# PEER layer on one core: weights per four rows, queries between V products, routing in four parts, gathers in turns of four

### What is the reference?

```python
def peer_ffn(x, w_query, sub_keys, u, v):
    b, s, dm = x.shape
    xt = x.reshape(b * s // PEER_CHUNK, PEER_CHUNK, dm)

    def chunk(xc):
        q = (xc @ w_query).reshape(PEER_CHUNK, PEER_HEADS, 2, PEER_D_HALF)
        sc = jnp.einsum('chpd,hpnd->chpn', q, sub_keys).astype(jnp.float32)
        s1, i1 = lax.top_k(sc[:, :, 0], PEER_TOPK)
        s2, i2 = lax.top_k(sc[:, :, 1], PEER_TOPK)
        ...
        best, pos = lax.top_k(cand, PEER_TOPK)
        experts = jnp.take_along_axis(cand_idx, pos, axis=-1)
        g = jax.nn.softmax(best, axis=-1)
        u_sel = u[experts]
        v_sel = v[experts]
        h = jax.nn.gelu(jnp.einsum('cd,chkd->chk', xc, u_sel), approximate=False)
        act = (h.astype(jnp.float32) * g).astype(v_sel.dtype)
        return jnp.einsum('chk,chkd->cd', act, v_sel)

    return lax.map(chunk, xt).reshape(b, s, dm)

def reference(x, norm1_g, w_in, ...):
    ...
        x = x + jnp.concatenate([moba_out, diff_out], axis=-1) @ w_out[l]
        x = x + peer_ffn(rms_norm(x, norm2_g[l]), peer_w_query[l], peer_sub_keys[l], peer_u[l], peer_v[l])
    return x
```

### What does the change do?

A group is now four pairs (64 groups, eight to a head). GELU, gate product and diagonals go by groups; the gate product of group g is issued after the dot products of group g+1. GpSimd issues four U gathers of group g and then four V gathers of group g-2. The rings have 10 and 8 buffers in place of 8 and 6. The routing of head i+1 is cut into four parts, one after each of the groups 1 to 4 of head i. Only the queries and key scores of heads 0 and 1 come before the V products; those of head i+2 stand between the V products of head i (each half of a head's queries in two parts of four products). In the head of the program the query product of head 0's second half now goes before the key scores of its first half. The tensors `sk_nat`, `logits` and `probsT` move to other addresses (left out of the diff).

```diff
--- before.py
+++ after.py
@@ -54,12 +54,17 @@
 QK_TENSOR = [2, 3, 0, 1]
 INSTANCES = MOBA_HEADS + 2 * DIFF_HEADS
 MIXES = MOBA_HEADS + DIFF_HEADS
-U_RING = 8
-V_RING = 6
+U_RING = 10
+V_RING = 8
 DIAG_RING = 8
+GROUP = 4
+LAG = 8
+QUERY_EVAC = 7
+SCORES_EVAC = 12
 PAIRS = HALVES * TOPK
 GATHERS = PEER_HEADS * PAIRS
-UNITS = PEER_HEADS * HALVES
+GROUPS = GATHERS // GROUP
+HEAD_GROUPS = PAIRS // GROUP
 G1, G2, GQK, GSUB = 0, 8, 16, 20
 N_GAINS = 21
 
...
@@ -251,6 +256,11 @@
         v_used = sem("v_used")
         y_ready = [sem(f"y_ready{h}") for h in range(HALVES)]
 
+        def place(n):
+
+            i, pair = divmod(n, PAIRS)
+            return i, *divmod(pair, TOPK)
+
         def need(eng, s, value):
 
             if not isinstance(value, int) or value > 0:
@@ -371,14 +381,15 @@
                                         bass.IndirectOffsetOnAxis(ap=expert[:, i, h, s:s + 1], axis=0))\
                     .then_inc(v_landed[n % V_RING], 16)
 
-            for u in range(UNITS + 1):
-                if u < UNITS and u % HALVES == 0:
-                    pool.wait_ge(expert_ready, u // HALVES + 1)
-                for s in range(TOPK):
-                    if u < UNITS:
-                        gather_u(u * TOPK + s)
-                    if u:
-                        gather_v((u - 1) * TOPK + s)
+            for g in range(GROUPS + LAG // GROUP):
+                if g < GROUPS:
+                    if g % HEAD_GROUPS == 0:
+                        pool.wait_ge(expert_ready, g // HEAD_GROUPS + 1)
+                    for n in range(g * GROUP, (g + 1) * GROUP):
+                        gather_u(n)
+                if g * GROUP >= LAG:
+                    for n in range(g * GROUP - LAG, (g + 1) * GROUP - LAG):
+                        gather_v(n)
 
         @block.scalar
         def _(act):
@@ -574,41 +585,49 @@
                     act.wait_ge(scores_done, hp - 1)
                 act.activation(qT[:, hp % 2, :], ps[2 + hp % 2][:, 0:SEQ], ACT.Copy).then_inc(query_ready, 1)
 
-            for hp in range(HP):
+            for hp in range(4):
                 query_evac(hp)
-                if hp == 0:
+                if hp == 1:
                     scores_evac(0)
-                elif hp > 1:
-                    scores_evac(hp - 1)
-            scores_evac(HP - 1)
+                    scores_evac(1)
+            scores_evac(2)
+            scores_evac(3)
 
             def gate_exp(i):
 
                 act.wait_ge(gexp_in, i + 1)
                 act.activation(gexp[:, :, i, :], gexp[:, :, i, :], ACT.Exp).then_inc(gexp_done, 1)
 
-            def gelu(u):
-
-                i, h = divmod(u, HALVES)
-                act.wait_ge(u_used, (u + 1) * TOPK)
-                act.activation(h_gelu[:, i, h, :], h_dot[:, i, h, :], ACT.Gelu).then_inc(gelu_done, 1)
+            def gelu(g):
+
+                i, h, s = place(g * GROUP)
+                act.wait_ge(u_used, (g + 1) * GROUP)
+                act.activation(h_gelu[:, i, h, s:s + GROUP], h_dot[:, i, h, s:s + GROUP], ACT.Gelu).then_inc(gelu_done, 1)
 
             def diagonal(n):
 
-                i, pair = divmod(n, PAIRS)
-                h, s = divmod(pair, TOPK)
+                i, h, s = place(n)
                 need(act, v_used, n - DIAG_RING + 1)
                 act.activation(diag[:, n % DIAG_RING, :], ident[:, :], ACT.Copy, scale=act_w[:, i, h, s:s + 1])\
                    .then_inc(diag_ready, 1)
 
             gate_exp(0)
-            for u in range(UNITS):
-                gelu(u)
-                act.wait_ge(act_ready, u + 1)
-                for n in range(u * TOPK, (u + 1) * TOPK):
-                    diagonal(n)
-                if u % HALVES == 0 and u // HALVES + 1 < PEER_HEADS:
-                    gate_exp(u // HALVES + 1)
+            for g in range(GROUPS + 1):
+                if g < GROUPS:
+                    gelu(g)
+                if g:
+                    act.wait_ge(act_ready, g)
+                    for n in range((g - 1) * GROUP, g * GROUP):
+                        diagonal(n)
+                        i, at = divmod(n, PAIRS)
+                        if i + 2 < PEER_HEADS:
+                            if at in (QUERY_EVAC, QUERY_EVAC + 4):
+                                query_evac(2 * (i + 2) + (at - QUERY_EVAC) // 4)
+                            if at in (SCORES_EVAC, SCORES_EVAC + 4):
+                                scores_evac(2 * (i + 2) + (at - SCORES_EVAC) // 4)
+                i, at = divmod(g, HEAD_GROUPS)
+                if at == 6 and i + 1 < PEER_HEADS:
+                    gate_exp(i + 1)
 
             act.wait_ge(v_used, GATHERS - TOPK)
             for c in range(2):
@@ -885,47 +904,55 @@
                 dve.scalar_tensor_tensor(expert[:, i, :, :].rearrange("p h s -> p s h"), first, float(N_KEYS), second,
                                          ALU.mult, ALU.add).then_inc(expert_ready, 1)
 
-            def route(i):
-
-                top_keys(2 * i)
-                values_at, last = top_keys(2 * i + 1)
-                last = top_candidates(i, values_at)
-                dve.wait_ge(dve_step, last)
-                experts(i)
-                dve.tensor_tensor(gexp[:, :, i, :], best[:, :, i, :], best[:, :, i, 0:1].to_broadcast([P, HALVES, TOPK]),
-                                  ALU.subtract).then_inc(gexp_in, 1)
-
-            def dots(u):
-
-                i, h = divmod(u, HALVES)
-                for s in range(TOPK):
-                    n = u * TOPK + s
+            values_at, positions_at = [0] * HP, [0] * PEER_HEADS
+
+            def route(i, part):
+
+                if part < 2:
+                    values_at[2 * i + part] = top_keys(2 * i + part)[0]
+                elif part == 2:
+                    positions_at[i] = top_candidates(i, values_at[2 * i + 1])
+                else:
+                    dve.wait_ge(dve_step, positions_at[i])
+                    experts(i)
+                    dve.tensor_tensor(gexp[:, :, i, :], best[:, :, i, :], best[:, :, i, 0:1].to_broadcast([P, HALVES, TOPK]),
+                                      ALU.subtract).then_inc(gexp_in, 1)
+
+            def dots(g):
+
+                for n in range(g * GROUP, (g + 1) * GROUP):
+                    i, h, s = place(n)
                     dve.wait_ge(u_landed[n % U_RING], 16 * (n // U_RING + 1))
                     dve.tensor_tensor_reduce(out=u_rows[:, n % U_RING, :], in0=u_rows[:, n % U_RING, :], in1=xg[:, h, :],
                                              scale=1.0, scalar=0.0, op0=ALU.mult, op1=ALU.add,
                                              accum_out=h_dot[:, i, h, s:s + 1])\
                        .then_inc(u_used, 1)
 
-            def weights(u):
-
-                i, h = divmod(u, HALVES)
-                if h == 0:
+            def weights(g):
+
+                i, h, s = place(g * GROUP)
+                if g % HEAD_GROUPS == 0:
                     dve.wait_ge(gexp_done, i + 1)
                     link(dve.tensor_reduce(gsum[:, 0, i, :], gexp[:, :, i, :], AX.X, ALU.add))
                     link(dve.reciprocal(gsum[:, 1, i, :], gsum[:, 0, i, :]))
                     link(dve.tensor_tensor(gate[:, i % 2, :, :], gexp[:, :, i, :],
                                            gsum[:, 1, i, :].unsqueeze(2).to_broadcast([P, HALVES, TOPK]), ALU.mult))
-                dve.wait_ge(gelu_done, u + 1)
-                dve.tensor_tensor(act_w[:, i, h, :], h_gelu[:, i, h, :], gate[:, i % 2, h, :], ALU.mult).then_inc(act_ready, 1)
+                dve.wait_ge(gelu_done, g + 1)
+                dve.tensor_tensor(act_w[:, i, h, s:s + GROUP], h_gelu[:, i, h, s:s + GROUP],
+                                  gate[:, i % 2, h, s:s + GROUP], ALU.mult).then_inc(act_ready, 1)
 
             dve.wait_ge(iota_ready, 1)
-            route(0)
+            for part in range(4):
+                route(0, part)
             dve.wait_ge(xg_ready, HALVES)
-            for u in range(UNITS):
-                dots(u)
-                weights(u)
-                if u % HALVES == 0 and u // HALVES + 1 < PEER_HEADS:
-                    route(u // HALVES + 1)
+            for g in range(GROUPS):
+                dots(g)
+                if g:
+                    weights(g - 1)
+                i, at = divmod(g, HEAD_GROUPS)
+                if 1 <= at <= 4 and i + 1 < PEER_HEADS:
+                    route(i + 1, at - 1)
+            weights(GROUPS - 1)
 
             dve.wait_ge(v_used, GATHERS)
             dve.tensor_copy(y_rows[:, 1, 0:COLS], ps[6][:, :]).then_inc(y_ready[1], 1)
@@ -1144,38 +1171,59 @@
                              start=True, stop=True)
                 ins.then_inc(scores_done, 1)
 
-            for hp in range(HP):
+            def query(hp, ks):
+
                 c = hp % 2
                 j = PROJ_CHUNKS + 4 + hp // 2
-                if c == 0:
-                    pe.wait_ge(w_loaded[j % W_LOADS], 16 * (j // W_LOADS + 1))
-                if hp >= 2:
```

(73 more changed lines are left out.)

### What did one profiled run look like?

How to read it: one execution, slowest core, us unless ns; L and a number is a source line. 1 busy time by engine, 2 the same in 40 slices (tenths; PEclk the granted TensorE clock), 3 DMA queues, 4 the chain that set the end, 5 groups by cost and what they waited for, 6 DMA issues and landing times.

```text
span 900.1 us, 6762 instructions
## 1 busy us (share of the span) xinstructions
PE 701.9 (78%) x2005; PEld 338.8 (38%) x2005; DVE 499.7 (56%) x1224; ACT 222.0 (25%) x504; POOL 564.0 (63%) x535
## 2 busy tenths in 40 slices
PE   5999998997777667776767677777676777777788
PEld 4877787884222222222222222222222222222233
DVE  5577724654644754485449444944493559444420
ACT  6568742123110111021202120212021202111111
POOL 6001000573777777777777777777787777777762
PEclk9999999998799999999999999999999999999999
DMA  8744221795799999999999999999999999999996
GB/s 324 265 163 152 88 67 48 252 399 226 226 389 381 386 355 410 409 409 350 381 380 384 340 409 410 384 361 374 382 357 361 409 410 379 388 409 410 409 378 222
DMA packets 91974, 297.88 MB, mean 331 GB/s; under 512 B 8721, under 2 KB 17058, under 8 KB 91938
## 3 DMA queue, kind: packets, MB, share of 16 engines
q0 software_dynamic: 73728, 268.47, 77.7%
q1 hardware_dynamic: 18210, 28.98, 9.5%
HBM read 296.36 MB, written 1.05 MB: 330 GB/s over the span
## 4 chain that ended last, share of the span: by engine, by line
POOL 33%; PE 27%; DMA 20%; issue 12%; DVE 5%; ACT 2%; SPq 0%; DVEq 0%
DMA v_rows<-in_peer_v_dram,expert 19%; POOL u_rows L361 17%; POOL v_rows L370 16%; PE bank L1175 10%; PE bank L1157 6%; PE bank L957 5%; PE bank L1015 1%; PE bank L1143 1%; DVE w_lo L644 1%; DMA u_rows<-in_peer_u_dram,expert 1%; DVE t_nmax L674 1%; DVE logits L671 1%; DMA x_sb<-in_x_dram 0%; PE bank L942 0%; ACT diag L601 0%
## 5 line engine op out<-in xcount | busy, mean ns | idle before, releaser
L1175 PE MATMUL bank<-v_rows,diag 128*128 128x512 f32 x1024 | 506.9, 623 | 178.7 <-DMA v_rows<-in_peer_v_dram,expert 163.4
L904 DVE CUSTOM_DVE_ANT_0 u_rows<-u_rows,xg 128x1024 f32<-128x1024 f32 x256 | 310.4, 1226 | 283.7 <-DMA u_rows<-in_peer_u_dram,expert 283.4
L1175 PEld LDWEIGHTS bank<-v_rows,diag 128*128 128x128 f32 x1024 | 179.6, 193 | 505.4 <-issue 328.5
L361 POOL DMA_INDIRECT u_rows<-in_peer_u_dram,expert x256 | 269.3, 1052 | 105.1 <-issue 77.5
L370 POOL DMA_INDIRECT v_rows<-in_peer_v_dram,expert x256 | 274.7, 1073 | 94.9 <-issue 53.9
L601 ACT ACTIVATE diag<-ident,act_w 128x128 f32<-128x128 f32 x256 | 90.5, 394 | 273.3 <-PE bank L1175 267.4
L594 ACT ACTIVATE h_gelu<-h_dot 128x16 f32<-128x16 f32 x16 | 3.4, 216 | 282.0 <-DVE h_dot L904 282.0
L1157 PE MATMUL bank<-featT,w_raw 128*128 128x256 f32 x256 | 58.0, 380 | 0.7 <-ACT featT L563 0.4
L1157 PEld LDWEIGHTS bank<-featT,w_raw 128*128 128x128 f32 x256 | 47.4, 190 | 7.0 <-issue 1.3
L279 POOL TENSOR_TENSOR normed<-qk_raw,t_qk_rs 128x512 f32<-128x512 f32 x4 | 4.1, 1043 | 67.8 <-DVE t_qk_rs L740 67.8
L957 PE MATMUL bank<-w_hi,xn_hi 128*128 128x512 f32 x112 | 45.5, 406 | 0.2 <-DVE xn_lo L767 0.2
(11 more groups left out here) (149 smaller groups left out, 407.1 us busy)
## 6 DMA issues: line engine op xcount, KB each, us to landing
w_raw<-in_w_in_dram SPq DMA_DIRECT2D x12, 1024.0 KB, 8.4
w_raw<-in_peer_w_query_dram SPq DMA_DIRECT2D x8, 1024.0 KB, 5.4
w_raw<-in_w_out_dram SPq DMA_DIRECT2D x4, 1024.0 KB, 5.2
u_rows<-in_peer_u_dram,expert POOLq DMA_INDIRECT x256, 6.6
v_rows<-in_peer_v_dram,expert POOLq DMA_INDIRECT x256, 6.6
x_sb<-in_x_dram SPq DMA_DIRECT2D x2, 512.0 KB, 3.7
out_dram<-y_rows SPq DMA_DIRECT2D x2, 512.0 KB, 4.6
g_row<-in_norm_g_dram SPq DMA_DIRECT2D x1, 512.0 KB, 13.4
```

The costliest lines, as they stand in the source:

```text
L361: pool.indirect_dma_start(u_rows[:, n % U_RING, :], None, peer_u[0], bass.IndirectOffsetOnAxis(ap=expert[:, i, h, s:s + 1], axis=0))\
L904: dve.tensor_tensor_reduce(out=u_rows[:, n % U_RING, :], in0=u_rows[:, n % U_RING, :], in1=xg[:, h, :], scale=1.0, scalar=0.0, op0=ALU.mul ...
L1175: ins = mm(ps[4 + 2 * h + c][:, :], diag[:, n % DIAG_RING, :], v_rows[:, n % V_RING, c * COLS:(c + 1) * COLS], start=False, stop=True, ski ...
```

### How fast was the old version?

| | value |
|---|---|
| time, median of 3 runs | 911.74 us (909.52 to 918.73) |
| span of the profiled execution | 900.1 us |
| PE busy | 701.9 us (78%) |
| DVE busy | 499.7 us (56%) |
| POOL busy | 564.0 us (63%) |
| ACT busy | 222.0 us (25%) |
| L1157 PE, query products, x256 | 58.0 us busy, 380 ns each |
| L1175 PE, V products, x1024 | 506.9 us busy, 623 ns each |
| L904 DVE, dot products, x256 | 310.4 us busy, 1226 ns each |
| DVE, wait for `u_rows` transfers ahead of L904 | 283.4 us |
| PE, wait for `v_rows` transfers ahead of L1175 | 163.4 us |

### Did it help?

New time over old: 0.938, so faster.

The kernel after takes 855.83 us (854.93 to 858.84, 4 runs) against 911.46 us before (909.52 to 918.73): ratio 0.938, 95% interval 0.932 to 0.943. The profiled execution after took 858.84 us with a span of 856.0 us.

A forecast was written before the change was run, and what follows sets the result against it. Gather transfers were taken to bound the PEER part: start 169.4, transfers 656, query weights 7, tail 9.5 and remaining stalls 12 give a span of 854 us. Adding 11.6 us from span to time gives 866 us, range 852 to 892.

The forecast's parts named there:

- The transfers bound the stage at 409 GB/s, and stalls lose some 68 us.: PEER stage: gathers carry 268.47 MB, at least 656 us at 409 GB/s; they end near 890 us instead of 822.
- The V products' wait for all queries loses about 18 us at the start.: Between 200 and 240 us: a V gather waits 11 us for TensorE, which does all queries first; 18 us lost.
- Later the rate sags because VectorE routes a head in one piece and no U buffer comes free; parts and deeper rings mend it.: After the start: rate sags to 368 GB/s, losing 10 us in a hundred; shorter routing parts and deeper rings remove this.
- The 58.0 us of query products move into TensorE's waits.: TensorE in the PEER part: query products fit into its 163.4 us of waits for V rows, off the path.
- The first gather comes 3.6 us later.: Stage start: first gather delayed by one query half, 58.0/16 = 3.6 us, from 165.8 to 169.4 us.
- Span 854 us.: Whole kernel: start 169.4, transfers 656, query weights 7, tail after last transfer 9.5, remaining stalls 12 us.
- Plus 11.6 us from span to time.: Whole kernel: time exceeds span by 11.6 us before the change; added to the span of 854 to give 866 us.
- The rival, 64 turns of the chain at 1 us each, 930 us.: Dot-to-V-product chain runs 64 times instead of 16; 1 us stall each gives 930 us; slower by over 1%: chance 0.03.

### Why the prediction came out right, and which steps of it failed

GpSimd issues 512 gathers one after another, each fetching 128 rows of 4 KB, in turn for U and for V; VectorE takes a dot product of each U row. The main cause of the measured 55.6 us (911.46 to 855.83): GpSimd's gathers are no longer held so long by VectorE's dot products, and the hole in the transfers at the start is gone. In the kernel before, replacing the dot product of two SBUF inputs by a sum of one input of the same length, with order and buffers kept, gives 864.64 us, a ratio of 0.944 to the kernel before: some 47 to 51 us are what the collisions cost. Undoing one part of the change at a time shows what each does in the kernel after: U and V gathers one by one, 886.88 us (+31.1); routing in one piece, 869.81 us (+14.0); all queries ahead of the V products, 869.14 us (+13.3). These sum to 58.4 us, close to the whole, though nothing makes such parts add up. By the ratios to the kernel before run beside them, 0.967, 0.949 and 0.950 against 0.938, the order is the same.

That the forecast of 866 us came within 10.2 us is in part luck. The later sag was put down to missing buffers, which were not missing; the part of the change that is worth most, the order of gathers, had no term; and 11.6 us were added that do not belong there.

- *The transfers bound the stage at 409 GB/s, and stalls lose some 68 us.* Right. The kernel after holds 407 to 410 GB/s from 240 us to 820 us, and with the sum in place of the dot there too, which takes its remaining collisions away, the rate there is the same.
- *The V products' wait for all queries loses about 18 us at the start.* Right in that all queries first is what stalls the start: with them put back there the rate from 200 to 220 us falls to 132 GB/s, and it costs 13.3 us. The way it stalls goes through ScalarE, whose gate exponential then comes behind its copies of all queries and scores: VectorE waited 14.16 us for it in the kernel before and 26.20 us with the queries put back, where a U gather then waited 15.99 us.
- *Later the rate sags because VectorE routes a head in one piece and no U buffer comes free; parts and deeper rings mend it.* This step failed. In the kernel before GpSimd waited for a U buffer once in the whole execution, 5.1 us near 227 us, and for V buffers 3.6 us in all between 290 and 880 us. The rate sagged because a gather that starts while a dot runs waits for its end (1.99 us at 402.88 us in place of 0.93); after a routing the piled-up dots run without a gap, and gather after gather was held; later ones still met a dot in its middle. The 67 gathers that met a dot with over 0.3 us left lost 41.3 us. With the sum for the dot, the same routing in one piece and the same 8 and 6 buffers ran at 409 GB/s. The routing in parts does help, 14.0 us: in one piece, with 10 and 8 buffers, no gather after the first waits over 0.5 us for a buffer, yet the gathers take 533.8 us of GpSimd in place of 510.7.
- *The order of gathers* had no term in the sum, though undoing it costs most, 31.1 us. In turns of four, U rows land 1.28 us apart and of 215 gathers that meet a dot 201 meet its last 0.3 us, 152 of these its last 0.1; one by one, they can meet any part of it (2.00, 1.45, 1.78 and 1.51 us in one stretch). Put alone into the kernel before, it gave 898.19 us, a ratio of 0.989 that is not clear of no change: the rate was 382 to 396 GB/s while routings in one piece went on, and 410 behind the last.
- *The 58.0 us of query products move into TensorE's waits.* Right; the rate is 407 to 410 GB/s while they run, and with all of them put back ahead of the V products it is no higher.
- *The first gather comes 3.6 us later.* Wrong in sign: it came 2.9 us earlier (162.82 against 165.76 us). In the kernel before VectorE waited twice for key scores (2.24 and 5.39 us), the second time for a score product behind another query product; now once, 4.95 us.
- *Span 854 us.* The profiled span is 856.0. The near match is two misses that cancel: the first gather came 6.6 us earlier than put in, and stalls, query weights and the end took 36.8 us beside the transfers in place of the 28.5 put in. How the 36.8 us divide was not measured. At the end the last eight V gathers wait for V products, up to 4.59 us.
- *Plus 11.6 us from span to time.* Mis-sized: in every execution with both numbers the time is 1.8 to 3.0 us over the span. The span of 900.1 us must then be that of a quicker execution than those that gave 911.74. Without it the forecast of 866 would have stood at 857.
- *The rival, 64 turns of the chain at 1 us each, 930 us.* It did not come: after the first, no gather waited over 0.9 us for a buffer up to 820 us.

The Trainium skill bears on the failed step. Its page "SBUF — State Buffer", section "Who interferes with whom", says that a VectorE instruction with two SBUF inputs contends with a GpSimd instruction that reads SBUF, and one with at most one input outside the two-port modes does not. The traces agree: gathers, which read their row numbers (`expert`) from SBUF, take up to 1.99 us under dots with two SBUF inputs and 0.94 us under sums with one.

Not tried: the deeper rings alone. The shorter lag and the weights per four rows were not undone by themselves either. The sum differs from the dot also in writing one value in place of a row; that the inputs matter and not the write rests on short routing instructions only. Why the order one by one stays out of step once it is (rows land as far apart as their gathers were issued, so nothing pulls it back) is argued from the timelines only; that the times of the kernel before spread over 904 to 921 us, and those of the two kernels with sums over about 2 us each, fits it.

### What carries over to other kernels?

Where GpSimd issues gathers back to back, look at the length of each gather before blaming buffers: a stretched instruction with the usual idle time ahead (here 1.99 us in place of 0.93, with 0.30 us ahead) is not short of a buffer. Then look at what VectorE runs at its start. Here an operation with one SBUF input in place of two gave back 47 to 51 us; work cut so that it leaves no pile was worth 14.0 us, and an order of issue in step with the landings 31.1 us, the latter only together with the rest of the change. A test that keeps length, order and buffers and takes one input away tells a collision from a lack of buffers; see that it changes as little else as it can.

### What did the runs show of the hardware?

- A gather that starts 0.05 us or more into a dot is held to the end of that dot (502 of 502 that start up to 1.0 us into one), and the gather does not hold the next dot in return: in the kernel before the gather of 405.17 us ran to 407.16, and dots followed one another every 1.14 us throughout (405.13, 406.27, 407.42).
- A gather's issue costs GpSimd 0.94 + 0.30 = 1.24 us and its transfer 0.524 MB / 409 GB/s = 1.28 us. With a margin of 0.04 us to a gather, GpSimd needs some 25 gathers to make up a loss of 1 us, so most of what the gathers lose goes into the time: 61.2 us less of GpSimd's time in them (544.0 to 482.8) made the kernel before 47 to 51 us faster.
- The time from issue to landing shows how far GpSimd runs ahead of the transfers: its median is 11.8 us in the kernel after and 6.6 us before. In the kernel after with the routing in one piece or all queries first it is 6.6 us (U) and 6.7 us (V) again, and with sums in place of dots 14.4 us.
